# Feed-forward part of a two-layer encoder, chunk by chunk of tokens in quarters of 8 up and 8 down steps

### What is the reference?

```python
def squared_relu_mlp(h, w_up, w_down):
    u = jax.nn.relu(h @ w_up)
    return (u * u) @ w_down
...
        xp = xp + rmsnorm(mp, g_post_mix[l])
        xs = xs + rmsnorm(ms, g_post_mix[l])
        xp = xp + rmsnorm(squared_relu_mlp(rmsnorm(xp, g_pre_ffn[l]), w_ffn_up[l], w_ffn_down[l]), g_post_ffn[l])
        xs = xs + rmsnorm(squared_relu_mlp(rmsnorm(xs, g_pre_ffn[l]), w_ffn_up[l], w_ffn_down[l]), g_post_ffn[l])
```

### What was edited?

The loops over chunks and hidden features change places. For each chunk FF goes over four quarters of the hidden features, and a quarter is 16 steps of 24 matmuls: 8 up steps, each with a weight unit of its own, then 8 down steps that sum over the quarter's 8 hidden tiles (before: 4 tiles and 12 matmuls to a sum). The unit list is repeated three times, once per chunk. At every step ScalarE rounds the unit four steps ahead and VectorE, no longer GpSimd, makes its low part. U is now UH and UL of one chunk; XRES and ACC of the norm behind FF move to buffers of one chunk (XF, AF). The norm of chunk c behind FF is placed in the first quarter of chunk c + 1, that of the last chunk behind FF as before; ahead of FF, the norm of chunk 2 is placed 8.5 ticks behind that of chunk 1 (before 4), and that of chunk 0 two ticks later.

```diff
-FF_GROUPS = 8
+FF_PARTS = 4
...
-        for f, reps in ((0, 1), (1, FF_GROUPS - 2), (FF_GROUPS - 1, 1)):
-            last = f == FF_GROUPS - 1
-            nxt = 4 if not last else 3 if layer == 0 else 0
-            per = add(dict(D=36, evD=36, uhi=12, um=12, uu=12, whi=4 + nxt, wlo=4 + nxt), quad, stage_loads(range(nxt)))
+        for c in range(3):
+            for f, reps in ((0, 1), (1, FF_PARTS - 2), (FF_PARTS - 1, 1)):
+                last = f == FF_PARTS - 1
+
+                more = 4 if not last or c < 2 else 3 if layer == 0 else 0
+                per = add(dict(D=16, evD=16, uhi=8, um=8, uu=8, whi=12 + more, wlo=12 + more), quad, quad, quad, stage_loads(range(more)))
...
-LAST_TICK = 17
-
-LATER = [(0, 4, 8), (-10.5, 0, 4)]
+LAST_TICK = 4
+
+FAR = 100
+LATER = [(0, FAR, 2 * FAR), (-8.5, 0, 8.5)]
...
# ScalarE, a quarter
+                        for t in range(16):
+                            if t < 8 or sec.last:
+                                act.wait_ge(sem["evD"], sec.at(i, "evD", t + 1))
+                            if t < 8:
...
+                                act.activation(of_chunk(UH, c, t), TU[:, t % 2, 0:w], ACT.Square).then_inc(sem["uhi"], 1)
+                            elif sec.last:
+                                square(even, 8 * c + t - 8, ac(even, c, t - 8)).then_inc(sem["sqo"], 1)
+                            if t < sec.per["wlo"]:
+                                u = t % 4
+                                uses = (2 if STAGE[u] == 0 else 1) * (t // 4) + (2 if u == 3 else 1)
+                                hi_unit(sec, i, t, u, uses, sec.at(i, "D", t + 1))
+                            if sec.f == 0 and c == 0:
+                                norm_at(odd, NORM_ON_FF + t)
+                            elif sec.f == 0:
+                                norm_at(even, FAR * (c - 1) + t + 1)
# VectorE, a quarter
+            def low_unit(sec, i, k, u):
+
+                dve.wait_ge(sem["whi"], sec.pick(i, sec.loaded + k + 1, sec.per["wlo"]))
+                dve.wait_ge(sem["wlo"], sec.pick(i, sec.loaded + k, sec.per["wlo"]))
+                dve.tensor_tensor(WL[u][:, :], WS[STAGE[u]][:, :], WH[u][:, :].bitcast(f32), ALU.subtract).then_inc(sem["wlo"], 1)
...
+                        for t in range(16):
                             dve.wait_ge(sem["D"], sec.at(i, "D", t + 1))
...
+                                dve.scalar_tensor_tensor(out=TU[:, t % 2, 0:w], in0=ps[:, t % 4, 0:w], scalar=0.0, in1=RB[:, o:o + w],
+                                                         op0=ALU.max, op1=ALU.mult).then_inc(sem["evD"], 1)
+                                dve.wait_ge(sem["evD"], sec.at(i, "evD", t + 1))
+                                dve.tensor_tensor(TS[:, t % 2, 0:w], TU[:, t % 2, 0:w], TU[:, t % 2, 0:w], ALU.mult).then_inc(sem["um"], 1)
+                                dve.wait_ge(sem["um"], sec.at(i, "um", t + 1))
+                                dve.wait_ge(sem["uhi"], sec.at(i, "uhi", t + 1))
+                                dve.tensor_tensor(of_chunk(UL, c, t), TS[:, t % 2, 0:w], of_chunk(UH, c, t).bitcast(f32), ALU.subtract)\
+                                    .then_inc(sem["uu"], 1)
+                            elif sec.f == 0:
+                                dve.tensor_copy(ac(even, c, t - 8), ps[:, t % 4, 0:w]).then_inc(sem["evD"], 1)
+                            else:
...
+                                dve.tensor_tensor(ac(even, c, t - 8), ps[:, t % 4, 0:w], ac(even, c, t - 8), ALU.add).then_inc(sem["evD"], 1)
+                            if t < sec.per["wlo"]:
+                                low_unit(sec, i, t, t % 4)
+                            if sec.f == 0 and c == 0:
+                                norm_at(odd, NORM_ON_FF + t)
+                            elif sec.f == 0:
+                                norm_at(even, FAR * (c - 1) + t + 1)
# TensorE, a quarter
+                        for t in range(16):
...
+                                pe.wait_ge(sem["evD"], sec.at(i, "evD", t - 3))
+                            weights(sec, i, t)
+                            if sec.f == 0 and t == 0:
+                                h_ready(odd, c)
+                            for m in range(N_MM):
+                                if sec.f == 0 and m % 6 == 0 and c == 0:
+                                    norm_until(odd, NORM_ON_FF + t - 1 + m / N_MM)
+                                elif sec.f == 0 and m % 6 == 0:
+                                    norm_until(even, FAR * (c - 1) + t + m / N_MM)
+                                if t < 8:
+                                    ins = product(ps[:, t % 4, :], w, c, t % 4, 0, m, XH, KT_D, (XL, 0))
+                                    continue
+                                k, p = m // 3, m % 3
+                                if t == 8 and p == 0:
+                                    pe.wait_ge(sem["uu"], sec.at(i, "uu", k + 1))
+                                ins = pe.matmul(ps[:, t % 4, 0:w], (WH, WH, WL)[p][t % 4][:, k * P:(k + 1) * P], of_chunk((UH, UL, UH)[p], c, k),
+                                                start=m == 0, stop=m == N_MM - 1, skip_group_check=False)
+                            ins.then_inc(sem["D"], 1)
...
-        for f in range(FF_GROUPS):
-            out += [columns(up, (4 * f + u) * P) for u in range(4)]
-            d = down[4 * P * f:4 * P * (f + 1)].reshape(4, P, 4, 2, P)
-            out += [d[:, :, u].transpose(1, 2, 0, 3).reshape(1, P, -1) for u in range(4)]
-        return out
+        for f in range(FF_PARTS):
+            out += [columns(up, (8 * f + u) * P) for u in range(8)]
+            out += [columns(down[8 * P * f:8 * P * (f + 1)], o * P) for o in range(8)]
+        return 3 * out
```

More of the change, by code:

```diff
@@ L91, with __init__ @@
 class Section:
-    def __init__(self, kind, layer, reps, per, units=0, att="", g0=0, proj=False, f=0, last=False, nxt=0):
+    def __init__(self, kind, layer, reps, per, units=0, att="", g0=0, proj=False, f=0, last=False, c=0):
         self.kind, self.layer, self.reps, self.per = kind, layer, reps, per
@@ L169, in make_sections @@
         out.append(Section("OUT", layer, 1, add(dict(D=16, evA=16, whi=8, wlo=8), quad, quad), units=8))
-        for f, reps in ((0, 1), (1, FF_GROUPS - 2), (FF_GROUPS - 1, 1)):
-            last = f == FF_GROUPS - 1
-            nxt = 4 if not last else 3 if layer == 0 else 0
-            per = add(dict(D=36, evD=36, uhi=12, um=12, uu=12, whi=4 + nxt, wlo=4 + nxt), quad, stage_loads(range(nxt)))
-            out.append(Section("FF", layer, reps, per, units=8, f=f, last=last, nxt=nxt))
+        for c in range(3):
[3 more added lines that the diff above has]
+                per = add(dict(D=16, evD=16, uhi=8, um=8, uu=8, whi=12 + more, wlo=12 + more), quad, quad, quad, stage_loads(range(more)))
+                out.append(Section("FF", layer, reps, per, units=16, f=f, last=last, c=c))
     base, unit, loaded = add(dict(whi=4, wlo=4), quad, {name: 1 for name in FROM_ONE}), 0, 4
@@ L198 @@
 JOBS = [(n, c, part) for n in range(5)
-        for c, part in (((0, "post"), (0, "pre"), (1, "post"), (2, "post"), (1, "pre"), (2, "pre")) if n % 2 else
-                        ((0, "post"), (1, "post"), (0, "pre"), (2, "post"), (1, "pre"), (2, "pre"))) if part in NORMS[n]]
+        for c in range(3) for part in ("post", "pre") if part in NORMS[n]]
 GAINS = [(which, layer) for which in ("pre_mix", "post_mix", "pre_ffn", "post_ffn") for layer in (0, 1)]
@@ L378, in ct, with of_chunk, xr, ac @@
             return buf[:, 8 * o + k * w:8 * o + (k + n) * w]
+        def of_chunk(buf, c, k, n=1):
+            w = CHUNKS[c][1]
+            return buf[:, k * w:(k + n) * w]
+        def xr(n, c, k, m=1):
+            return of_chunk(XF, c, k, m) if n in (2, 4) else ct(XRES, c, k, m)
+        def ac(n, c, k, m=1):
+            return of_chunk(AF, c, k, m) if n in (2, 4) else ct(ACC, c, k, m)
         def gain(which, k):
@@ L529, in _ @@
                     with runs(sp, sec) as i:
-                        load_quad(sec, i, 0)
-                        load_quad(sec, i, 4, sec.nxt)
+                        for q in range(0, sec.per["wlo"], 4):
+                            load_quad(sec, i, q, min(4, sec.per["wlo"] - q))
             for name in ("kst", "vst", "ost"):
@@ L552, in norm @@
                 cols = slice(8 * o, 8 * (o + w))
[L553 to L558, removed]
+                if what in ("post_pow", "pre_pow"):
                     j = JOBS.index((n, c, what[:-4]))
@@ L599, in _ @@
                         if sec.layer == 1:
-                            norm_at(2, NORM_ON + s)
+                            norm_at(2, 2 * FAR + 1 + s)
                 elif sec.kind == "ATT":
@@ L663, in _ @@
                     with runs(pool, sec) as i:
[L664 to L678, removed]
+                        odd, even = 1 + 2 * sec.layer, 2 + 2 * sec.layer
+                        if sec.last:
+                            n, c = (even, sec.c - 1) if sec.c else (odd, 1)
```

(91 more changed lines are left out.)

66 lines of the change are left out of this document (20 added, 46 removed).

### Where does the old version spend its time?

One profiled execution on the slowest core, in us unless ns is written; L12 is line 12 of the kernel. 1 busy time (PEld: TensorE's weight loads), 2 busy tenths in 40 slices (PEclk: granted clock), 3 DMA queues, 4 the chain that ended last, 5 costly groups with the idle time before them and its releaser, 6 DMA issues.

```text
span 2991.9 us, 49575 instructions
## 1 busy us (share of the span) xinstructions
PE 2832.4 (95%) x18736; PEld 2705.8 (90%) x18736; DVE 1449.5 (48%) x3544; ACT 854.3 (29%) x1562; POOL 679.4 (23%) x433
## 2 busy tenths in 40 slices
PE   7899999998999999999979999998989999999996
PEld 7788888797999999999978888887889999999996
DVE  6666655556433333333465565555473333333334
ACT  4344433353111111111233333335331111111121
POOL 1121100254121221212331100005431212122123
PEclk9999999999999999999989999999999999999998
DMA  5121111332111111101131211113311111011103
GB/s 195 65 85 72 67 68 67 104 150 87 47 57 34 51 35 49 51 33 56 65 117 70 86 57 57 57 62 139 138 74 50 47 38 56 28 56 35 49 36 120
DMA packets 58573, 210.32 MB, mean 70 GB/s; under 512 B 6952, under 2 KB 16560, under 8 KB 55136
## 3 DMA queue, kind: packets, MB, share of 16 engines
q1 hardware_dynamic: 54928, 173.32, 16.3%
q0 software_dynamic: 3552, 35.73, 3.0%
HBM read 163.36 MB, written 51.97 MB: 72 GB/s over the span
## 4 chain that ended last, share of the span: by engine, by line
PE 84%; DVE 6%; issue 5%; ACT 2%; POOL 1%; DMA 1%; SPq 0%; DVEq 0%; ACTq 0%; POOLq 0%
PE ps L1322 70%; PE ps L1432 4%; PE ps L1450 3%; PE ps L1397 2%; DVE XL L977 2%; PE ps L1446 1%; PE ps L1407 1%; DVE ACC L967 1%; PE ps L1409 1%; PE ps L1417 1%; DVE PR L1119 1%; ACT Kh L867 1%; DMA BIAS<-alibi 1%; PE ps L1309 1%; ACT Qh L863 1%
## 5 line engine op out<-in xcount | busy, mean ns | idle before, releaser
L1322 PE MATMUL ps<-XH,WH 128*128 128x384 f32 (+1 forms) x3096 | 1030.3, 333 | 26.2 <-DVE WL L1011 11.5
L1322 PE MATMUL ps<-XL,WH 128*128 128x384 f32 (+1 forms) x3096 | 1033.3, 334 | 0.0
L1322 PE MATMUL ps<-XH,WL 128*128 128x384 f32 (+1 forms) x3096 | 1027.3, 332 | 0.0
L547 POOL TENSOR_TENSOR WL<-WS,WH 128x1024 fp32r<-128x1024 f32 x205 | 498.6, 2436 | 1777.9 <-ACT WH L689 1683.2
L1322 PE MATMUL ps<-U,WH 128*128 128x384 f32 (+1 forms) x3072 | 755.7, 330 | 0.0
L1322 PEld LDWEIGHTS ps<-XH,WH 128*128 128x128 f32 x3096 | 588.4, 190 | 34.9 <-issue 21.8
L1322 PEld LDWEIGHTS ps<-XL,WH 128*128 128x128 f32 x3096 | 588.3, 190 | 11.8 <-issue 11.8
L1322 PEld LDWEIGHTS ps<-XH,WL 128*128 128x128 f32 x3096 | 588.0, 190 | 10.0 <-issue 9.9
L1322 PEld LDWEIGHTS ps<-U,WH 128*128 128x128 f32 x3072 | 545.5, 188 | 0.0
L1322 PE MATMUL ps<-U,WL 128*128 128x384 f32 (+1 forms) x1536 | 505.7, 329 | 0.0
L689 ACT CAST WH<-WS 128x1024 fp32r<-128x1024 f32 x209 | 217.7, 1044 | 643.3 <-PE ps L1322 628.2
(11 more groups left out here) (123 smaller groups left out, 2151.6 us busy)
## 6 DMA issues: line engine op xcount, KB each, us to landing
WS<-w_in SPq DMA_DIRECT2D x209, 512.0 KB, 4.5
k_out<-KT SPq DMA_DIRECT2D x16, 672.0 KB, 3.0
x_scr<-XRES POOLq DMA_DIRECT2D x6, 1536.0 KB, 5.5
XRES<-x_scr POOLq DMA_DIRECT2D x6, 1536.0 KB, 7.8
v_out<-VT SPq DMA_DIRECT2D x16, 544.0 KB, 4.8
o_scr<-OT SPq DMA_DIRECT2D x14, 544.0 KB, 2.7
BIAS<-nc_scr SPq DMA_DIRECT2D x8, 672.0 KB, 4.7
toep_scr<-rel_scr SPq DMA_DIRECT2D x1, 5120.0 KB, 22.6
```

The costliest lines, as they stand in the source:

```text
L547: pool.tensor_tensor(WL[u][:, :], WS[STAGE[u]][:, :], WH[u][:, :].bitcast(f32), ALU.subtract)\
L1322: return pe.matmul(bank[:, 0:w], wt, xt, start=m == 0, stop=m == 3 * tiles - 1, skip_group_check=False)
```

### How long did it take before?

| | |
|---|---|
| time, median of 3 | 2991.83 us |
| profiled execution: its time, its span | 2993.74 us, 2991.9 us |
| busy share PE, PEld, DVE, ACT, POOL | 95%, 90%, 48%, 29%, 23% |
| mean granted TensorE clock | 0.98 |
| DMA: bytes, mean rate | 210.32 MB, 70 GB/s |
| chain that ended last: PE, DVE, issue, ACT, POOL | 84%, 6%, 5%, 2%, 1% |

### What did the forecast say?

TensorE, never idle in mid feed-forward, was taken as the bound, so only edge losses and new waits count: 64 us of waits against 35 won, about 29 us slower, 3020 us, between 2972 and 3052.

### Did it help?

Change in run time: +1.7%.

The kernel takes 3043.43 us (median of 4 runs, 3039.32 to 3045.91) against 2992.67 us before (4 runs): ratio 1.0169, 95% interval 1.0155 to 1.0183, so 51 us slower. The profiled execution took 3045.91 us, its span is 3044.1 us.

The account below looks back on a forecast made before the run.

Parts of the forecast that it names:

- Where TensorE stands: First quarters of the feed-forward: VectorE's lag ends as a TensorE wait at the first down step, which wants all eight hidden tiles.
- The term of the cost: New TensorE waits: 6, 12, 16 us in layer 0's first quarters, 6, 4, 8 in layer 1's, 2 in six others; together 64.
- The steady state: Up steps: a serial VectorE-ScalarE loop of about 3.5 us with handovers, against steps of 4.2 us (384 columns) and 3.5 (320).
- The term of the gain: TensorE time lost at the feed-forward's edges, between layers and in the tail: some 45 us, of which 35 may come back.
- The weight traffic: Weight loads, tripled, stay hidden: a unit every 3.5 us is 150 GB/s, and 198 GB/s is seen in a window.

### Why was the prediction right on the direction and short on the size?

The forecast was 28 us slower (3020 us, range 2972 to 3052); measured were 51 us slower, 3043.43 us. That the time still lies in the range is in part luck: the cost and the gain were both put at about half of what they came to, and the two errors offset each other.

**The main cause** is VectorE's program in the first quarter of each chunk (the 16 steps beside which a norm runs). An up step with the weight unit's low part fills 3.1 to 3.2 us of VectorE's loop, and the norm of a neighbouring chunk puts up to 17 us of pieces between these steps (0.7 diagonal, 7.9 residual, 4.5 low part of the next input, 3.3 sums, and small ones), so that a step beside a large piece takes 5.1 to 9.7 us (in layer 0's chunk 1; 7.1 with half a residual) while TensorE makes one every 4.16 us; TensorE then waits for what VectorE owes it. The six first quarters lose 115 us, the eighteen others 2.9 us; 87 of the 115 us are in layer 0 and in chunk 0 of layer 1. In the other two, chunks 1 and 2 of layer 1 with 28 us, a late weight load holds VectorE's order up as well (below). The cause was shown from both loads on VectorE and from the place of the waits: with 15/16 of those low parts left out the kernel took 3007.4 us (36 back), with most of the norm's large pieces on VectorE left out 2993.1 us (50 back), with the norm's statistics and broadcast placed later, and one norm started later, 3018.8 us (25 back), and with the short low parts and the later statistics together 2972.2 us (71 back), 20 us below the kernel before. Of the 36 us that the short low parts gave back, 17 came from layer 0 and layer 1's chunk 0, 19 from the two quarters with the late load. Giving the low parts of these quarters back to GpSimd made the kernel slower (3079.0 us, with the later statistics 3056.2): GpSimd's work then held up pieces of VectorE's and the norm's power on GpSimd came later, so those two runs do not decide.

**Where TensorE stands was named only in part.** The forecast had it wait at the first down step, for the eight low tiles of the squared hidden values. That wait exists (12.6 us in the whole run, and 6.3 us at two first down steps that the profile puts down to no one); it is where layer 1's chunks 1 and 2 lose most, but in the other four quarters it is not the first to come. TensorE's own program has the norm's statistics matmul in the seventh step of layer 0's chunks 1 and 2 and in the third and eleventh step of chunk 0; it waited 10.6 and 13.3 us there in chunks 1 and 2, and 52 us for such sums in the whole run, 12.5 of which are in OUT. Placed later, these waits left the quarters, and only 25 us came back, because the next waits on VectorE took their place.

**The term of the cost** was 52 us for the first quarters and 12 us for the narrow chunk's others. Measured: 115 and 2.9 us. For layer 0 the forecast had 6, 12 and 16 us, measured 23.4, 18.8 and 22.2; for layer 1 it had 6, 4 and 8, measured 22.4, 12.7 and 15.7. The worst is chunk 0: the norms of chunks 1 and 2 ahead of the feed-forward run there. The first group of the kernel before lost 14.1 us to the same two norms; the forecast took that as something to win, but it stayed and grew to 23.4 and 22.4 us, with the low part now between the norms' pieces. With short low parts alone it was 16.8 and 19.0 us, with the later pieces alone 14.9 and 11.8, with both 4.9 us in either layer: both carry it. Part of the missing size is what a wait leaves behind: layer 0's chunk 1 lost 14.7 us in its seventh step, 10.6 of wait, 1.4 of the statistics itself and 2.7 of matmuls at the lower clock.

**The steady state was right, and a little better than forecast.** The narrow chunk was given no slack, with 3.5 us a loop against a 3.52 us step. The trace shows 3.10 us from bank to bank (1390.51 to 1393.61 us), and its other quarters lose under 1 us each.

**The term of the gain** was 35 us. Counted the same way, the 52 us that the feed-forward lost before are replaced by the new loss, 12.3 us come back between the layers and 5.0 us at the end: 70 us against the 118 and 4 us more in OUT. Both sides of the sum came out at about twice the forecast, so their difference did too.

**The weight traffic stayed hidden in all but two quarters.** The forecast had it hidden everywhere. It was 345 MB instead of 210, and for 180 us at a stretch TensorE was busy throughout at 125 GB/s. Summed over the run, ScalarE's waits for loads of WS (292 us, 15 before) do not set the time: in the six runs with one part or another changed they were 275 to 367 us and the kernel took 2972 to 3079 us (285 us in the fastest, 275 us in one of 3007 us). But in the first quarters of layer 1's chunks 1 and 2 ScalarE waited 7.7 and 6.3 us for one load, VectorE 8.1 and 6.8 us behind it, and the steps around the first down step lost 7.6 and 11.2 us, 19 of the 28 us lost there. The loss goes with that wait: where other edits left chunk 1 with a longest wait of 4.2 and 2.6 us among its up steps, it lost 5.1 and 2.6 us instead of 12.7; in chunk 2, where most of the norm was left out and the wait stayed at 6.8 us, it still lost 13.5 of 15.7. No run moved the loads alone, so their share is not shown, nor that the 1.5 MB load of the residual issued just ahead of them makes them late. A fourth buffer WS was not tried.

**What stays open:** with low parts short and statistics late, chunks 1 and 2 of layer 0 still lost 9.8 and 13.7 us, with waits for the low tiles, the diagonal and a weight unit among them; how these share the rest was not measured. In layer 1's chunks 1 and 2 it is open how much is the late loads and how much VectorE's own work.

### What carries over to other kernels?

Work that is put "where the engine has time" has to be counted in the stage where that engine has other work, not over the whole span: VectorE was busy 58% here, and TensorE waited for it, because the low part of every weight unit and the norm of a chunk fell into the same sixteen steps. The same goes for loads: counted over the whole run they were hidden, and in two quarters they were not. Where several engines work through fixed programs, ask for each engine which of its instructions comes first in its order that needs the late engine; a small matmul for a statistic placed early stops all the large ones behind it. And a second engine that takes over a piece brings its own order and its own access to memory with it.

### What did the runs show of the hardware?

GpSimd's low parts held VectorE up. With the low parts of the first quarters on GpSimd, VectorE's multiplication of two SBUF tiles took 2.14 us and a subtraction 2.60 us instead of 0.56 us each, just while GpSimd was subtracting (two low parts, 5.09 us); four multiplications that read one operand from PSUM kept their 2.2 us beside another low part. The Trainium skill, "SBUF — State Buffer", section "Who interferes with whom", says that a VectorE instruction with two SBUF inputs contends with a GpSimd instruction that reads SBUF, and calls the port pair that the two share "an exclusive lock"; the trace agrees, with these numbers.

After the 10.6 us wait in layer 0's chunk 1 the granted clock was 0.50 from 1050 to 1060 us, the 1.2 GHz level, 0.86 over the next 10 us and 1.00, which is 2.4 GHz, over the 10 us behind them. The matmuls behind the wait came 0.32 us apart, and 0.17 us apart once the clock was back, so this wait cost 2.7 us more than it lasted. The Trainium skill, "TensorE: Matmul & The Clock Gate", section "What's actually happening", describes two levels of which the lower is the idle one and activity releases the higher; the windows here agree.
